# Two weight blocks of the last expert in a place of their own, in a two-layer trunk with a mixture of experts

## The chip, the core and the metric

The kernel runs on one core of one Trainium2 chip. The metric is the time of one execution on the device in microseconds (us): 1340.89 us before the change, the median of 3 runs (1340.61 to 1341.29). Lower is better. All inputs and weights lie in HBM and are float32; the output is written back to HBM.

## What is computed

256 tokens of width 1024 go through two layers. Each layer has a mixer (a gated linear recurrence in the first, chunked attention against shared keys and values in the second), then a mixture of 32 experts, then a gated embedding. The part that the change touches is the mixture:

```python
def hier_moe(h, w_group, b_group, w_expert, b_expert, w_gate, w_up, w_down):
    # top-1 group of 4, then top-2 of its 8 experts: a token goes to 2 of 32 experts
    ...
    def expert_block(args):
        tok, e = args
        xb = t[tok]
        hid = jax.nn.silu(xb @ w_gate[e]) * (xb @ w_up[e])     # (1024, 512) each
        return hid @ w_down[e]                                 # (512, 1024)
    ...

for i in range(2):
    x = x + mixer_i(rmsnorm(x, norm_mix[i]))
    x = x + hier_moe(rmsnorm(x, norm_ffn[i]), ...)
    x = x + (p[i] @ ple_w_proj[i]) * jax.nn.sigmoid(rmsnorm(x, norm_ple[i]) @ ple_w_gate[i])
return rmsnorm(x, final_norm)
```

Each of the matrices w_gate, w_up and w_down of an expert has 2 MB. In a layer that makes 96 blocks of 2 MB, 192 MB, and every one of them is used once.

## The kernel before

**The ring.** `ring` holds 8 slots of 2 MB (128 partitions x 4096 floats). All large weights pass through it, and SyncE (SP) issues their transfers from one queue, in program order, each behind a wait for its slot. In the dense parts (phases a, b and c: the projections ahead of, between and behind the mixtures) slots 0 to 5 take blocks (`DENSE_RING`), slot 6 holds `w_lo` and slot 7 work data (`bench`). In the mixtures all 8 slots take expert blocks.

**Dense products.** They run in three passes over split numbers: ScalarE (`high`) copies a 128x512 piece of a block into `w_hi`, VectorE (`low`) writes the rest into `w_lo`, and TensorE multiplies both with `hT_hi` and `hT_lo`, the split activations. These three buffers, `hT_hi`, `hT_lo` and `w_hi`, lie behind one another and have 8, 8 and 16 KB per partition, 4 MB together. Between the last mixing product (the semaphore `added`) and the first dense block behind the experts nothing reads or writes them.

**The expert phase.** A pass of the loop (a body) handles 8 experts with 24 blocks, and four bodies make a layer (`BODIES`). Block k of a body belongs to expert k // 3 and lies in slot k % 8; the function `expert_slots` says which of an expert's three slots is gate, up and down (gate and up are always neighbours). Expert 7 of a body has gate in block 21 (slot 5), up in 22 (slot 6), down in 23 (slot 7). Experts are counted through a layer here: expert 31 is number 7 of the fourth body, expert 30 number 6, expert 29 number 5.

TensorE's work for an expert: 32 column products with gate and up (L1546; written as one line, two records each in the trace, 64 per expert), once `moe_landed` of both slots is reached (`here`); ScalarE's silu, VectorE's product, a transpose (L1551), ScalarE's copy; the down products (L1564), once the down block has landed; and for every four experts a scatter into `acc` (L1573) and the gather of the next four (L1522).

**SP's order.** Ahead of the experts it issues the blocks 0 to 7 in the order `PREFETCH = (5, 0, 1, 2, 7, 3, 6, 4)`, each behind its slot's last dense use: slot 6 behind `added`, slot 4, the last one, behind `proj_ps`, the embedding products of the routing phase (L1482). Then block k + 8 goes out once block k has been read (`wait_read`: `h_ps` for gate and up, `y_ps` for down). In the fourth body the same for 16 more blocks. Behind it `after_experts` loads the dense blocks, j into slot j, behind the last expert block of that slot; the first is a `ple_w_gate` block. Its first half is split (L389, L398) ahead of the copy of `acc` into `hn` (L594, L895) with which the gated embedding begins.

**Between `added` and expert 0** lies the routing phase: transposes (L1265), router products (L1469), embedding products (L1482) and some thirty small VectorE instructions, whose result starts the loops of all engines.

## Time and profile before

| | us |
|---|---|
| median of 3 runs | 1340.89 |
| the profiled execution | 1341.24 |
| its span, first to last instruction | 1339.4 |
| TensorE busy | 918.8 (69%) |
| TensorE's weight loads | 614.8 (46%) |
| VectorE / ScalarE / GpSimd busy | 352.0 / 348.4 / 13.8 |
| HBM read / written, MB | 455.19 / 1.05 |
| mean granted TensorE clock | 0.877 of full speed |

The profile is of one execution, and its times count from the first instruction. The span is 1.8 us shorter than the execution's own time. Layer 0's expert phase lies between about 180 and 640 us, layer 1's between about 844 and 1303. A row with the engine SPq is the issue of a transfer by SP; its duration is that of the issue alone, which grows when the queue is full, and not that of the transfer. PE is TensorE, DVE VectorE, ACT ScalarE.

### The profile page before, as it was taken

Reading aid. Unit: us, or ns where it says so; the run is one execution under the profiler, and the core shown is the slowest. Engines: PE = TensorE matmul, PEld = TensorE weight load, DVE = VectorE, ACT = ScalarE, POOL = GpSimd, SP = SyncE. Lnnn points to the kernel's source line nnn. Section 1 sums busy time; section 2 is a strip of 40 time slices with the busy share of each in tenths; the row PEclk is TensorE's granted clock in tenths of the full one; section 3 lists DMA queues with packets and bytes.
Section 4 is the critical chain, followed back from the end, with each engine's and each line's share of the span. In section 5 each row is a group of like instructions: output and inputs, shape, how many; then the busy total and the mean of one; then the engine's idle time right before and its main releaser. Section 6 shows DMA issues by size and latency. Waiting matters only on the chain.

```text
span 1339.4 us, 20844 instructions
## 1 busy us (share of the span) xinstructions
PE 918.8 (69%) x8853; PEld 614.8 (46%) x8853; DVE 352.0 (26%) x829; ACT 348.4 (26%) x756; POOL 13.8 (1%) x29
## 2 busy tenths in 40 slices
PE   7998985565656646555979868856665656575666
PEld 6887853242333424333669646533333323242335
DVE  5755431011011101011654464111110111010125
ACT  6654431010011011001755644201101110010026
POOL 1000000000000000000000000000000000000000
PEclk9989999797788888788989879988978889797889
DMA  9833669999999999999974133899999999999981
GB/s 353 303 120 126 249 253 422 422 419 420 419 420 422 418 424 418 420 423 402 323 246 152 70 126 134 326 421 421 416 419 424 421 420 420 420 422 420 422 344 47
DMA packets 82784, 457.73 MB, mean 342 GB/s; under 512 B 9320, under 2 KB 11904, under 8 KB 66304
## 3 DMA queue, kind: packets, MB, share of 16 engines
q1 hardware_dynamic: 79920, 453.37, 84.0%
q10 hardware_dynamic: 2768, 2.88, 0.8%
q8 instruction: 84, 1.38, 0.4%
q14 instruction: 12, 0.10, 0.0%
HBM read 455.19 MB, written 1.05 MB: 341 GB/s over the span
## 4 chain that ended last, share of the span: by engine, by line
PE 46%; DMA 39%; DVE 6%; ACT 3%; issue 3%; SPq 3%; DVEq 0%; ACTq 0%
DMA ring<-in_moe_w_up_dram 36%; PE pb L1546 11%; PE pb L1319 7%; PE pb L1301 7%; PE pb L1522 5%; PE acc L1573 4%; PE pb L1564 4%; PE acc L1338 3%; SPq L428 3%; DMA ring<-in_ple_w_gate_dram 2%; PE pb L1482 1%; PE pb L1611 1%; DVE w_lo L398 1%; DVE hT_lo L911 1%; PE pb L1551 1%
## 5 line engine op out<-in xcount | busy, mean ns | idle before, releaser
L1546 PE MATMUL pb<-ring,work 128*32 128x256 f32 x4096 | 299.9, 457 | 252.1 <-DMA ring<-in_moe_w_up_dram 251.8
L1546 PEld LDWEIGHTS pb<-ring,work 128*32 128x32 f32 x4096 | 164.8, 131 | 381.5 <-issue 335.6
L1129 DVE TENSOR_TENSOR work<-work,pb 128x128 f32<-128x128 f32 x64 | 18.4, 288 | 521.3 <-ACT work L759 521.3
L759 ACT ACTIVATE work<-pb 128x128 f32<-128x128 f32 x64 | 17.8, 278 | 496.8 <-PE pb L1546 496.8
L1564 PE MATMUL pb<-ring,work 128*32 128x256 f32 x2048 | 123.8, 382 | 25.0 <-ACT work L761 25.0
L398 DVE TENSOR_TENSOR w_lo<-ring,w_hi 128x512 fp32r<-128x512 f32 x176 | 114.7, 690 | 68.8 <-ACT w_hi L389 65.1
L389 ACT ACTIVATE w_hi<-ring 128x512 fp32r<-128x512 f32 x176 | 104.7, 631 | 90.2 <-PE pb L1301 40.1
L1134 DVE COPY work<-pb 32x256 f32<-32x256 f32 x128 | 54.3, 424 | 178.4 <-PE pb L1564 177.6
L1564 PEld LDWEIGHTS pb<-ring,work 128*32 128x32 f32 x2048 | 61.6, 109 | 68.6 <-ACT work L761 31.2
L766 ACT ACTIVATE work<-pb 32x256 f32<-32x256 f32 x128 | 47.8, 373 | 134.4 <-PE pb L1564 132.8
L1522 PE MATMUL pb<-work,hn 128*128 128x128 f32 x512 | 65.3, 290 | 16.1 <-issue 16.0
L1522 PEld LDWEIGHTS pb<-work,hn 128*128 128x128 f32 x512 | 64.0, 205 | 26.2 <-issue 25.3
L1573 PE MATMUL acc<-work 128*128 128x512 f32 x128 | 58.7, 601 | 17.3 <-DVE work L1134 17.3
L1319 PE MATMUL pb<-w_hi,hT_hi 128*128 128x512 f32 x160 | 64.6, 404 | 6.3 <-DVE hT_lo L911 2.8
L1319 PE MATMUL pb<-w_hi,hT_lo 128*128 128x512 f32 x160 | 63.3, 396 | 0.0
L1319 PE MATMUL pb<-w_lo,hT_hi 128*128 128x512 f32 x160 | 63.2, 395 | 0.0
L1301 PE MATMUL pb<-hT_hi,w_hi 128*128 128x256 f32 x192 | 55.1, 287 | 4.2 <-ACT hn L660 2.5
L1301 PE MATMUL pb<-hT_hi,w_lo 128*128 128x256 f32 x192 | 55.1, 287 | 0.0
L1301 PE MATMUL pb<-hT_lo,w_hi 128*128 128x256 f32 x192 | 55.0, 287 | 0.0
L1551 PE MATMUL pb<-ident,work 128*128 128x128 f32 x64 | 21.0, 328 | 45.8 <-DVE work L1129 45.8
L1124 DVE TENSOR_TENSOR work<-pb,gains 128x512 f32<-128x512 f32 x32 | 22.1, 692 | 106.2 <-PE pb L1522 106.2
L1573 PEld LDWEIGHTS acc<-work 128*128 128x128 f32 x128 | 23.0, 189 | 47.5 <-ACT work L766 24.5
(227 smaller groups left out, 949.6 us busy)
## 6 DMA issues: line engine op xcount, KB each, us to landing
ring<-in_moe_w_down_dram SPq DMA_DIRECT2D x64, 2048.0 KB, 28.9
ring<-in_moe_w_gate_dram SPq DMA_DIRECT2D x64, 2048.0 KB, 30.8
ring<-in_moe_w_up_dram SPq DMA_DIRECT2D x64, 2048.0 KB, 30.8
ring<-in_a_w_in_dram SPq DMA_DIRECT2D x7, 2048.0 KB, 17.1
ring<-in_ple_w_gate_dram SPq DMA_DIRECT2D x4, 2048.0 KB, 27.9
ring<-in_w_kv_dram SPq DMA_DIRECT2D x4, 2048.0 KB, 27.1
ring<-in_a_w_o_dram SPq DMA_DIRECT2D x2, 2048.0 KB, 18.7
ring<-in_b_w_q_dram SPq DMA_DIRECT2D x2, 2048.0 KB, 20.6
```

The source lines that it names most:

```text
L389: act.activation(w_hi[:, k % SPLIT_BUFS], piece(key, u), ACT.Copy).then_inc(hi_ready, 1)
L398: dve.tensor_tensor(w_lo[:, at], piece(key, u), w_hi[:, at].bitcast(F32), ALU.subtract).then_inc(lo_ready, 1)
L428: sp.dma_start(dst, src).then_inc(moe_landed[layer][s], 16)
L766: act.activation(y_sb[at:at + SLOTS, 256 * g:256 * g + 256], pb[SLOTS * g:SLOTS * g + SLOTS, 3, 0:256], ACT.Copy).then_inc(done[layer], 1)
L1134: last = dve.tensor_copy(y_sb[at:at + SLOTS, 256 * g:256 * g + 256], pb[SLOTS * g:SLOTS * g + SLOTS, 3, 0:256])
L1301: last = pe.matmul(pb[:, banks[m // 2], SEQ * (m % 2):SEQ * (m % 2) + SEQ], w[:, P * m:P * m + P], x_t[:, c], start=c == 0 and m % 2 == 0 ...
L1319: last = pe.matmul(pb[:, banks[t], :], x_t[:, c, P * t:P * t + P], w, start=c == 0 and i == 0, stop=c == NC - 1 and i == 2)
L1338: last = pe.matmul(acc[:, t, BANK * m:BANK * m + BANK], x_t[:, c, P * t:P * t + P], w, start=False, stop=True, skip_group_check=True)
L1522: last = pe.matmul(pb[:, j, P * c:P * c + P], hn[:, t, 4 * j + c], pick[:, t].rearrange("p e s -> p (e s)"), start=t == 0, stop=t == NT - 1)
L1546: last = pe.matmul(pb[SLOTS * g:SLOTS * g + SLOTS, 2, 0:256], xg[:, c, at:at + SLOTS], ring[:, s_gate:s_gate + 2, cut:cut + P], start=c == ...
L1564: last = pe.matmul(pb[SLOTS * g:SLOTS * g + SLOTS, 3, 0:256], hidT[:, SLOTS * c:SLOTS * c + SLOTS], ring[:, s_down, cut:cut + 256], start= ...
L1573: last = pe.matmul(acc[:, t, BANK * j:BANK * j + BANK], pick_gT[:, P * t:P * t + P], y_sb[:, BANK * j:BANK * j + BANK], start=False, stop= ...
```

## The change

A buffer `parked` of 2 x 2 MB is laid over `hT_hi`, `hT_lo` and `w_hi`. SP loads gate and up of expert 31 into it (`load_parked`), behind slot 6's block and ahead of slot 4's. In the fourth body it leaves blocks 21 and 22 out. The dense blocks for slots 5 and 6 wait for that slot's last block which is not parked. On TensorE the fourth body is written out behind a loop of three, with `parked` in the place of the two slots for its last expert, and the waits for landings count 16 less per round for slots 5 and 6.

```diff
--- before.py
+++ after.py
@@ -76,6 +76,8 @@
 PROJ = 10
 DENSE_RING = RING - 2
 W_LO_SLOT, BENCH_SLOT = RING - 2, RING - 1
+PARKED = (BODY_BLOCKS - 3, BODY_BLOCKS - 2)
+PARKED_SLOTS = tuple(k % RING for k in PARKED)
 PIECE = BANK
 PIECES = SLOT // PIECE
 SPLIT_BUFS = PIECES
@@ -129,9 +131,11 @@
         hn = sb("hn", [P, NT, NC, P])
         qT_hi = nc.alloc_sbuf_tensor_at("qT_hi", [P, NC, SEQ], F32R, offset=hn_at)
         qT_lo = nc.alloc_sbuf_tensor_at("qT_lo", [P, NC, SEQ], F32R, offset=xs_at)
+        parked_at = -(-nc.sbuf_base // 32) * 32
         hT_hi = sb("hT_hi", [P, NC, SEQ], F32R)
         hT_lo = sb("hT_lo", [P, NC, SEQ], F32R)
         w_hi = sb("w_hi", [P, SPLIT_BUFS, PIECE], F32R)
+        parked = nc.alloc_sbuf_tensor_at("parked", [P, 2, SLOT], F32, offset=parked_at)
         w_lo = nc.alloc_sbuf_tensor_at("w_lo", [P, SPLIT_BUFS, PIECE], F32R, offset=ring_at + 4 * SLOT * W_LO_SLOT)
         ident = sb("ident", [P, P])
         before = sb("before", [P, P])
@@ -247,6 +251,7 @@
         landed = [sem(f"landed{s}") for s in range(RING)]
         moe_landed = [[sem(f"moe_landed{la}_{s}") for s in range(RING)] for la in range(2)]
         moe_freed = sems("moe_freed")
+        parked_in = sems("parked_in")
         out_done = sem("out_done")
         hi_ready, lo_ready, piece_used = sem("hi_ready"), sem("lo_ready"), sem("piece_used")
 
@@ -427,6 +432,12 @@
                     dst = ring[:, s, :].rearrange("p (c n) -> p c n", c=4)
                 sp.dma_start(dst, src).then_inc(moe_landed[layer][s], 16)
 
+            def load_parked(layer):
+
+                for n, w in enumerate((moe_w_gate, moe_w_up)):
+                    sp.dma_start(parked[:, n], w[layer][EXPERTS - 1].rearrange("(p c) n -> p (c n)",
+                                                                               c=NC)).then_inc(parked_in[layer], 16)
+
             def wait_read(layer, before, k):
 
                 e, s = k // 3, k % RING
@@ -451,12 +462,16 @@
                         else:
                             wait_used(sp, phase, max(j for j in range(len(blocks)) if j % DENSE_RING == slot))
                         load_expert(layer, 0, slot)
+                        if slot == W_LO_SLOT:
+                            load_parked(layer)
                     with sp.Fori(0, BODIES - 1) as i:
                         it = r * BODIES + i
                         for k in range(BODY_BLOCKS):
                             wait_read(layer, it * BODY_E, k)
                             load_expert(layer, i, k + RING)
                     for k in range(BODY_BLOCKS - RING):
+                        if k + RING in PARKED:
+                            continue
                         wait_read(layer, r * EXPERTS + (EXPERTS - BODY_E), k)
                         load_expert(layer, BODIES - 1, k + RING)
                     sp.wait_ge(rounds_ready[layer], 1)
@@ -466,7 +481,9 @@
                 more = sp.value_load(more_i[0:1, layer:layer + 1], min_val=0, max_val=7)
                 for j, src in enumerate(blocks):
                     if j < DENSE_RING:
-                        wait_read(layer, more * EXPERTS + (EXPERTS - BODY_E), BODY_BLOCKS - RING + place[phase, j][0])
+                        s = place[phase, j][0]
+                        wait_read(layer, more * EXPERTS + (EXPERTS - BODY_E),
+                                  max(k for k in range(BODY_BLOCKS) if k % RING == s and k not in PARKED))
                     else:
                         wait_used(sp, phase, j - DENSE_RING)
                     load((phase, j), src)
@@ -1503,17 +1520,21 @@
                 pe.wait_ge(rounds_ready[layer], 1)
                 rounds = pe.value_load(rounds_i[0:1, layer:layer + 1], min_val=1, max_val=8)
                 with pe.Fori(0, rounds) as r:
-                    with pe.Fori(0, BODIES) as i:
-                        it = r * BODIES + i
+                    with pe.Fori(0, BODIES - 1) as i:
                         for b in range(BATCHES):
-                            experts(layer, it, b)
+                            experts(layer, r, i, b, ())
+                    for b in range(BATCHES):
+                        experts(layer, r, BODIES - 1, b, PARKED)
                 return rounds
 
-            def experts(layer, it, b):
+            def experts(layer, r, i, b, resident):
+                it = r * BODIES + i
+                in_body = 16 * BODY_BLOCKS // RING
 
                 def here(slot, k):
 
-                    pe.wait_ge(moe_landed[layer][slot], it * (16 * BODY_BLOCKS // RING) + 16 * (k // RING + 1))
+                    in_round = BODIES * in_body - (16 if slot in PARKED_SLOTS else 0)
+                    pe.wait_ge(moe_landed[layer][slot], r * in_round + i * in_body + 16 * (k // RING + 1))
 
                 pe.wait_ge(pick_ready[layer], it * BATCHES + (b + 1))
                 for j in range(2):
@@ -1535,8 +1556,13 @@
                     first = 3 * e % RING
                     k_of = {(first + n) % RING: 3 * e + n for n in range(3)}
                     at = SLOTS * (e % BATCH_E)
-                    here(s_gate, k_of[s_gate])
-                    here(s_up, k_of[s_up])
+                    both = ring[:, s_gate:s_gate + 2]
+                    if k_of[s_gate] in resident:
+                        both = parked
+                        pe.wait_ge(parked_in[layer], r * 32 + 32)
+                    else:
+                        here(s_gate, k_of[s_gate])
+                        here(s_up, k_of[s_up])
 
                     for c in range(NC):
                         if e % BATCH_E == 0 and c % 4 == 0:
@@ -1544,7 +1570,7 @@
                         for g in range(COLS):
                             cut = BANK * c + P * g
                             last = pe.matmul(pb[SLOTS * g:SLOTS * g + SLOTS, 2, 0:256],
-                                             xg[:, c, at:at + SLOTS], ring[:, s_gate:s_gate + 2, cut:cut + P],
+                                             xg[:, c, at:at + SLOTS], both[:, :, cut:cut + P],
                                              start=c == 0, stop=c == NC - 1, tile_position=(0, SLOTS * g))
                     last.then_inc(h_ps[layer], 1)
                     pe.wait_ge(hid_ready[layer], it * BODY_E + (e + 1))
```

SP's queue ahead of layer 0's expert loop. Before, the last two prefetched blocks are those of slot 6 (behind `added`) and slot 4 (behind `proj_ps`):

```order
L428 DMA ring<-in_moe_w_up_dram 128x4096 [waits o_ps]
L428 DMA ring<-in_moe_w_gate_dram 128x4096 [waits lo_ready]
L428 DMA ring<-in_moe_w_gate_dram 128x4096 [waits added]
L428 DMA ring<-in_moe_w_up_dram 128x4096 [waits proj_ps]
L454 UNCONDITIONAL_BRANCH
```

And changed:

```order
L433 DMA ring<-in_moe_w_up_dram 128x4096 [waits o_ps]
L433 DMA ring<-in_moe_w_gate_dram 128x4096 [waits lo_ready]
L433 DMA ring<-in_moe_w_gate_dram 128x4096 [waits added]
L438 DMA parked<-in_moe_w_gate_dram 128x4096
L438 DMA parked<-in_moe_w_up_dram 128x4096
L433 DMA ring<-in_moe_w_up_dram 128x4096 [waits proj_ps]
L467 UNCONDITIONAL_BRANCH
```

Two transfers without a wait of their own stand between the two.

SP's queue at the end of layer 0's fourth body. Before, the last four expert blocks are down of expert 30, gate and up of expert 31, down of expert 31, then come the dense blocks for slots 0 and 1:

```order
L428 DMA ring<-in_moe_w_down_dram 128x4x1024 [waits h_ps0]
L428 DMA ring<-in_moe_w_gate_dram 128x4096 [waits h_ps0]
L428 DMA ring<-in_moe_w_up_dram 128x4096 [waits y_ps0]
L434 REGISTER_ALU
L428 DMA ring<-in_moe_w_down_dram 128x4x1024 [waits y_ps0]
L463 TENSOR_LOAD rounds_i [waits rounds_ready0]
L440 REGISTER_ALU
L440 COMPARE_AND_BRANCH
L466 TENSOR_LOAD more_i
L466 ISA x2
L434 ISA
L414 DMA ring<-in_ple_w_gate_dram 128x8x512 [waits h_ps0] x2
```

And changed:

```order
L433 DMA ring<-in_moe_w_down_dram 128x4x1024 [waits h_ps0]
L445 REGISTER_ALU
L433 DMA ring<-in_moe_w_down_dram 128x4x1024 [waits y_ps0]
L478 TENSOR_LOAD rounds_i [waits rounds_ready0]
L451 REGISTER_ALU
L451 COMPARE_AND_BRANCH
L481 TENSOR_LOAD more_i
L481 ISA x2
L445 ISA
L419 DMA ring<-in_ple_w_gate_dram 128x8x512 [waits h_ps0] x2
```

Between the down blocks of experts 30 and 31 the two others are gone, with their waits for products of expert 28.

TensorE at the end of layer 0's experts, from the down products of expert 30 to the scatter. Before, this is the end of the loop's body:

```order
L1564 MATMUL pb<-ring,work 32x256 [waits y_act0,y_dve0,moe_landed0_4,hidT_ready0]
L1564 MATMUL pb<-ring,work 32x256 x15
L1546 MATMUL pb<-ring,work 32x256 [waits moe_landed0_6,moe_landed0_5]
L1546 MATMUL pb<-ring,work 32x256 x31
L1550 REGISTER_ALU
L1551 MATMUL pb<-ident,work 128x128 [waits hid_ready0]
L1564 MATMUL pb<-ring,work 32x256 [waits y_act0,y_dve0,moe_landed0_7,hidT_ready0]
L1564 MATMUL pb<-ring,work 32x256 x15
L1573 MATMUL acc<-work 128x512 [waits y_dve0,y_act0]
```

And changed, behind the loop:

```order
L1590 MATMUL pb<-ring,work 32x256 [waits y_act0,y_dve0,moe_landed0_4,hidT_ready0]
L1590 MATMUL pb<-ring,work 32x256 x15
L1562 ISA
L1572 MATMUL pb<-parked,work 32x256 [waits parked_in0]
L1572 MATMUL pb<-parked,work 32x256 x31
L1576 REGISTER_ALU
L1577 MATMUL pb<-ident,work 128x128 [waits hid_ready0]
L1590 MATMUL pb<-ring,work 32x256 [waits y_act0,y_dve0,moe_landed0_7,hidT_ready0]
L1590 MATMUL pb<-ring,work 32x256 x15
L1599 MATMUL acc<-work 128x512 [waits y_dve0,y_act0]
```

The gate/up products read `parked` and wait for `parked_in0`, no longer for the landings in slots 5 and 6; what stands around them is the same.

## Rows read from the trace of the kernel before

**Rows 1.** Windows: us, busy of each engine (x), clock, DMA share, GB/s.
```profile
184.00:624.00 440.00, 264.86 (x3239) 151.13 (x3237) 52.88 (x141) 50.74 (x137) 0.00 (x0) 0.85 1.01 419
848.00:1289.00 441.00, 265.21 (x3237) 151.07 (x3238) 52.87 (x141) 50.74 (x137) 0.00 (x0) 0.86 1.01 419
624.00:637.00 13.00, 9.95 (x100) 5.02 (x101) 1.34 (x4) 1.74 (x5) 0.00 (x0) 0.74 1.03 375
```

**Rows 2.** Waits of all engines: us in total, times, longest.
```profile
PE pb L1546 <- DMA ring<-in_moe_w_up_dram: 251.8, 43, 12.5
```

**Rows 3.** Timeline, PE, layer 0's last experts: start, duration, [idle before <-releaser].
```profile
609.98 3.66 PE L1546 MATMUL pb<-ring,work 128*32 128x256 f32 x64 [1.24 <-DMA ring<-in_moe_w_up_dram]
...
615.04 1.93 PE L1564 MATMUL pb<-ring,work 128*32 128x256 f32 x32 [0.37 <-ACT work L761]
624.89 6.50 PE L1546 MATMUL pb<-ring,work 128*32 128x256 f32 x64 [7.91 <-DMA ring<-in_moe_w_up_dram]
...
632.79 1.93 PE L1564 MATMUL pb<-ring,work 128*32 128x256 f32 x32 [0.37 <-ACT work L761]
635.81 0.67 PE L1573 MATMUL acc<-work 128*128 128x512 f32 x1 [1.08 <-DVE work L1134]
```

**Rows 4.** Timeline, PE, layer 1's last experts.
```profile
1274.07 3.66 PE L1546 MATMUL pb<-ring,work 128*32 128x256 f32 x64 [0.55 <-DMA ring<-in_moe_w_up_dram]
...
1289.01 5.54 PE L1546 MATMUL pb<-ring,work 128*32 128x256 f32 x64 [7.94 <-DMA ring<-in_moe_w_up_dram]
...
1298.98 3.67 PE L1573 MATMUL acc<-work 128*128 128x512 f32 x8 [1.08 <-DVE work L1134]
```

**Rows 5.** Timeline, SP: the DMAs issued in layer 0's last experts.
```profile
586.85 1.43 SPq L428 DMA_DIRECT2D ring<-in_moe_w_gate_dram  x1
...
608.79 0.38 SPq L428 DMA_DIRECT2D ring<-in_moe_w_down_dram  x1
610.61 15.54 SPq L414 DMA_DIRECT2D ring<-in_ple_w_gate_dram  x2
```

**Rows 6.** Chain of waits, end of layer 0's experts: start, us, what.
```profile
610.61 25.93 DMA ring<-in_ple_w_gate_dram
...
639.75 1.24 DVE hn L895
```

**Rows 7.** Timeline, ACT, end of layer 1's experts.
```profile
1299.25 2.19 ACT L389 ACTIVATE w_hi<-ring 128x512 fp32r<-128x512 f32 x4 [0.51 <-DMA ring<-in_ple_w_gate_dram]
```

**Rows 8.** Timeline, SP: the DMAs issued ahead of layer 0's experts.
```profile
150.41 9.54 SPq L428 DMA_DIRECT2D ring<-in_moe_w_gate_dram  x2
176.35 0.33 SPq L428 DMA_DIRECT2D ring<-in_moe_w_up_dram  x1
184.24 0.40 SPq L428 DMA_DIRECT2D ring<-in_moe_w_down_dram  x1
```

**Rows 9.** Timeline, SP: the DMAs issued ahead of layer 1's experts.
```profile
810.03 9.82 SPq L428 DMA_DIRECT2D ring<-in_moe_w_gate_dram  x2
```

**Rows 10.** DMA issues, 150 to 180 us: count, KB, median us to landing.
```profile
ring<-in_moe_w_up_dram SPq DMA_DIRECT2D x1, 2048.0 KB, 9.3
```

**Rows 11.** DMA, 166 to 176 us, in 40 slices of 0.25 us.
```profile
GB/s 393 66 0 0 0 0 0 33 0 0 0 0 0 0 0 0 0 0 0 0 0 0 0 0 0 0 0 0 0 0 0 0 0 0 0 0 0 0 0 0
```

**Rows 12.** Timeline, PE, layer 0's first experts.
```profile
172.63 3.68 PE L1482 MATMUL pb<-ring,work 128*128 128x512 f32 x8
176.36 3.84 PE L1522 MATMUL pb<-work,hn 128*128 128x128 f32 x32
...
187.17 3.64 PE L1546 MATMUL pb<-ring,work 128*32 128x256 f32 x64
```

**Rows 13.** DMA, 826 to 840 us, in 40 slices of 0.35 us.
```profile
GB/s 187 47 0 0 0 0 0 0 0 0 0 0 0 23 0 0 0 0 0 0 0 0 0 0 0 0 0 0 0 0 0 0 0 0 0 0 0 0 0 0
```

**Rows 14.** Timeline, PE: the first row of the loop's second pass, layer 0.
```profile
278.53 5.46 PE L1522 MATMUL pb<-work,hn 128*128 128x128 f32 x32 [2.74 <-issue]
```

**Rows 15.** Timeline, PE, layer 1: the embedding products ahead of the experts.
```profile
834.95 5.63 PE L1482 MATMUL pb<-ring,work 128*128 128x512 f32 x8
```

## The prediction

> **What bounds the kernel now.** I read the share of each stretch first. From 184 to 624 us and from 848 to 1289 us, which is 881 of the 1339.4 us of the span, the DMA engines are busy with a share of 1.01 and move 419 GB/s; TensorE is busy for 265 of 440 us [rows 1]. The waits of all engines say the same from the other side: the one large wait of TensorE is that of the gate/up products for the block of up weights, 251.8 us in 43 pieces [rows 2]. So the two expert phases are a stream of 2 MB weight blocks, and their length is a number of blocks times the time of one.
>
> That time is read at the end of layer 0. The gate/up products of expert 30 start at 609.98, those of expert 31 at 624.89, both the moment their up block lands [rows 3]; between lie three blocks (down of 30, gate and up of 31), so one takes 14.91 / 3 = 4.97 us. Layer 1 gives (1289.01 - 1274.07) / 3 = 4.98 us [rows 4], and 2.097 MB at 419 GB/s give 5.0.
>
> Next I asked how the stream begins and ends, since a block taken out of it is worth its time only if neither end is pinned by something else. Its end: expert 31's down block is issued at 608.79, and the first dense block (`ple_w_gate`) at 610.61 [rows 5]; the chain of waits goes through that dense block, 25.93 us from issue to landing, into the splitting and the copy at 639.75 [rows 6]. So in layer 0 the stream is still the bound one block beyond the experts. In layer 1 the two are close: the dense block lands at 1299.25 [rows 7], the scatter starts at 1298.98 [rows 4], and the copy waits for the scatter. Its beginning: block 8 is issued at 184.24 [rows 8], the moment expert 0's gate/up products have read slot 0. Before it there is a hole. The block for slot 6 goes out at 150.41 + 9.54 = 159.95 us (its issue waits for `added`), and slot 4's only at 176.35, when the embedding products have left the slot [rows 8]. In layer 1 slot 6 goes at 810.03 + 9.82 = 819.85 [rows 9].
>
> **The change part by part.**
>
> *Two blocks leave the stream.* Gate and up of expert 31 (blocks 21 and 22 of the last body) are gone from the SP queue, in both layers: 2 x 4.97 = 9.94 us per layer, 19.9 in all, if the rest stays as it is. Step by step at the end of layer 0: block 20 (down of 30) lands at 609.98 + 4.97 = 614.95 as before; block 23 lands behind it at 619.9 instead of 629.9; the dense block at 636.54 - 9.94 = 626.6. Expert 31's gate/up products need nothing from the stream any more. They follow expert 30's down products at 615.04 + 1.93 = 617.0 and, without an idle stretch ahead, run as expert 30's did: start to down products 5.06 us (609.98 to 615.04), so the down products start at 622.0, for which block 23 is there since 619.9. From there 635.81 - 632.79 = 3.02 us to the scatter: 625.0 instead of 635.81, that is 10.8 earlier [rows 3]. What is late next is the dense block, 9.94 earlier, so the copy at 639.75 comes at 629.8. Layer 1: expert 30 starts at 1274.07, so expert 31's scatter comes at 1274.07 + 5.06 + 1.93 + 5.06 + 3.02 = 1289.1 instead of 1298.98, 9.8 to 9.9 earlier; the dense block at 1289.3. I take 9.94 for each layer.
>
> *Does the stream stay full?* Block 23 still waits for expert 29's down products, as before, and goes out at 608.79 [rows 5]. Ahead of it then lie only the rest of block 19 (1.2 us) and block 20 (4.97): 6.2 us of work, where before two more blocks lay between. A block alone in the queue lands 9.3 us after its issue at most [rows 10], of which 4.97 are its own, so up to 4.3 us of latency against 6.2 us of cover (5.5 in layer 1, where block 19 lands right after the issue). Cost zero, at worst nothing above 0.5 us per layer. The dense blocks behind it go into slots 0 and 1, which expert 29's gate/up products have read before its down products.
>
> *Two blocks enter the hole.* They are queued behind slot 6's block and need 9.94 us. In layer 0 slot 6's data end at about 166.5, and then the DMA engines move nothing till 176: 37 of 40 slices of 0.25 us are at 0, one has 33 GB/s [rows 11]. That is a hole of 176.35 - 166.5 = 9.85 us against a need of 9.94: the parked pair ends about 176.5, and slot 4's block, issued at 176.35, finds the engines free by the time its own latency is over. It took 9.3 us and landed at 185.6 [rows 10]; expert 1 starts at 187.17 [rows 12]. Even 1.5 us later it would delay nobody, and a late expert 1 would not move block 8, which hangs on expert 0. In layer 1 the hole is from 826.7 to 840 and beyond, 13 us or more [rows 13]. Cost zero.
>
> *What lies in the hole on the path.* From the last mixing product to expert 0 runs the routing, which sets when block 8 is issued, microsecond for microsecond. It now runs beside a full DMA queue for 10 us more. It has no transfer of its own; what it can wait for is its code. The profile does not show code loading under load there; the nearest row is TensorE's start of a new pass of the expert loop under a full queue, 2.74 us of idle with "issue" as its reason [rows 14]. At the first entry, with the queue idle, there is none: the gather products start at 176.36, right behind the embedding products (172.63 + 3.68) [rows 12]. Bounds: 0 and 2 x 2.74 = 5.5 us for both layers. I take 0, the nearer of the two by what is executed: straight code, and a loop entered for the first time.
>
> *TensorE's program.* The last of four passes is written out behind the loop, and the waits for landings take one or two register operations more per expert. They stand ahead of waits for landings that last 0.5 to 12.5 us [rows 2 to 4] and are hidden. Uncovered they would cost what a step of the queue costs, some hundredths of a us, where experts 0 to 2 run without a wait. One jump back per layer goes. The Trainium skill (Runtime: NRT & Kernel Launch, Instruction fetch mechanics) says that a taken branch out of the fetched window costs a fetch before execution goes on; with [rows 14] the trace agrees, 2.74 us. By that rule the written-out pass starts 2.74 us earlier in each layer, and 1315.5 would be the time (rival C); the path runs through the stream there, and TensorE waits for blocks soon after.
>
> *Clock.* The four dense and routing stretches are moved by 10 or 20 us, and the granted clock in them is not the same in the two layers: the same eight embedding products took 3.68 us in layer 0 [rows 12] and 5.63 in layer 1 [rows 15]. Such a stretch can fall either way: bounds -3 and +3 us, taken 0.
>
> **Sum.** 1341.24 (the profiled execution's time: span 1339.4 and 1.8 around it) - 19.9 = 1321.3. The median of the runs, 1340.89, lies 0.35 lower: 1321.0.
>
> **The rivals.**
>
> *A, the routing pays a part.* Each layer's routing or loop entry waits once for code, at the price of [rows 14]: 1321.0 + 5.5 = 1326.5. For it: the only such waits in the trace lie under a full queue. Against it: that start follows a jump back, and the straight code under a full queue waits for blocks and for the other engines' results alone [rows 3, 4].
>
> *B, layer 0's hole is too small.* Need and hole are equal within 0.1 us. If slot 4's block came so late that expert 1 and with it the slots freed by it starved the stream by the two blocks, layer 0 would win nothing: 1331. Against it: block 8 hangs on expert 0, and the blocks 8 to 10 are 15 us of work ahead of block 11, the first that waits for expert 1.
>
> *C, more is won.* The start of the last pass is on the path after all, and its 2.74 us go in each layer; or a stretch gets the better clock: 1321.0 - 5.5 = 1315.5. Against it: the stall stands ahead of an expert whose successors wait up to 7.9 us for their blocks [rows 3, 4].
>
> *D, slower.* One mechanism: code loading queues behind the parked transfers in the routing phase. With three blocks queued ahead of it at 160 us (slot 6 and the pair, 3 x 4.97 = 14.9 us) a fetch in the straight code between 160 and 176 us would wait out the queue, expert 0 and block 8 would start up to 14.9 us later in each layer, and 2 x (14.9 - 9.94) = +9.9 gives 1350.8. It decides from a stall above 9.94 us per layer. Against it speaks [rows 14]: with five blocks queued (25.93 us from issue to landing [rows 6]) the stall is 2.74 us and not 20. The Trainium skill (DMA: Bandwidth & Descriptors, Queues, rings and completion order) has each DMA engine go round-robin over the queue rows, a packet at a time; by that a code fetch on a queue of its own doesn't wait out the weights, and D would be worth nothing.
>
> *E, nothing moves.* Something other than the stream sets the end of the phase, and the blocks were hidden: 1341. Against it [rows 2, 3, 6].
>
> **How the numbers follow.** Forecast 0.77, A 0.09, B 0.04, C 0.05, D 0.03, E 0.02. Within 0.2% (2.7 us) is what a measurement here can't tell from no change. Forecast, A, B and C are all faster by more than that: 0.95; same 0.02; slower 0.03. The forecast's own range is 1318 to 1324; with A and the near side of C the range for 8 in 10 is 1317 to 1327.
>
> **What would show it.** In the profile after: DMA share about 1 from 166 to 176.5 us; block 8 issued at 184 to 185; expert 31's gate/up products directly behind expert 30's down products, 3.7 us long and with no wait for DMA; the dense block landing at 626 to 627; the last scatter at about 1279 (1289.1 less the 9.94 of layer 0); 62 gate and 62 up transfers into the ring and 2 of each into the parked buffer. Wrong would be: a wait of TensorE or SP between 160 and 184 us that is longer than before, a gap in the DMA's 1.0 after 608, or the products in the parked buffer waiting for it.

## The result: 20 us faster, as forecast, by a path that was off in two places

The changed kernel takes 1320.01 us, the median of 4 runs (1318.09 to 1321.59), against 1340.75 us before in the same comparison (4 runs). The ratio is 0.9851, 95% interval 0.9832 to 0.987; 1340.75 x 0.0149 = 20.0 us, with an interval of 17.4 to 22.5. The forecast was 1321.0 from 1340.89, with 1317 to 1327 as its range.

The profiled execution took 1321.44 us with a span of 1319.3, 20.1 less than before. Its stretches, read as in [rows 1] (us, then busy time of each engine with its number of records, granted clock, DMA share, GB/s); the first is the routing phase of layer 0:

```profile
160.00:182.00 22.00, 20.36 (x160) 14.64 (x164) 10.80 (x45) 12.29 (x23) 2.85 (x1) 1.00 0.93 375
184.00:614.00 430.00, 258.87 (x3205) 148.35 (x3204) 51.71 (x138) 49.48 (x134) 0.00 (x0) 0.86 1.01 418
838.00:1269.00 431.00, 263.97 (x3205) 151.95 (x3206) 51.87 (x139) 49.72 (x134) 0.00 (x0) 0.86 1.01 417
```

The expert phases run at the same rate as before; by how much they are shorter, the table below says. The routing phase, in which the DMA engines moved next to nothing for 10 us [rows 11], now has a DMA share of 0.93 (0.48 in the same window before). The large wait is still there, 9 us smaller than in [rows 2], with two waits fewer:

```profile
PE pb L1572 <- DMA ring<-in_moe_w_up_dram: 242.6, 41, 12.5
```

SP's queue ahead of the experts, layer 0 and layer 1 (start, duration of the issue), to be read against [rows 8] and [rows 9]:

```profile
159.00 0.43 SPq L438 DMA_DIRECT2D parked<-in_moe_w_gate_dram  x1
159.48 0.43 SPq L438 DMA_DIRECT2D parked<-in_moe_w_up_dram  x1
175.34 0.33 SPq L433 DMA_DIRECT2D ring<-in_moe_w_up_dram  x1
183.23 0.40 SPq L433 DMA_DIRECT2D ring<-in_moe_w_down_dram  x1
```

```profile
809.83 0.43 SPq L438 DMA_DIRECT2D parked<-in_moe_w_up_dram  x1
830.15 0.33 SPq L433 DMA_DIRECT2D ring<-in_moe_w_up_dram  x1
837.75 0.39 SPq L433 DMA_DIRECT2D ring<-in_moe_w_down_dram  x1
```

The pair goes out right behind slot 6's block (158.96 us). Slot 4's block follows 16.4 us after slot 6's and block 8 another 7.9 us later, both as before. The pair's landing times, from issue, in the DMA view of 155 to 190 us:

```profile
parked<-in_moe_w_gate_dram SPq DMA_DIRECT2D x1, 2048.0 KB, 12.5
parked<-in_moe_w_up_dram SPq DMA_DIRECT2D x1, 2048.0 KB, 16.9
```

159.48 + 16.9 = 176.4 us is where the second one lands; the forecast had about 176.5. Expert 1 starts without a wait for its blocks at 186.16, which answers to 187.17 in [rows 12]. TensorE at the end of layer 0, against [rows 3]:

```profile
609.24 3.66 PE L1572 MATMUL pb<-ring,work 128*32 128x256 f32 x64 [0.99 <-DMA ring<-in_moe_w_up_dram]
...
614.31 1.93 PE L1590 MATMUL pb<-ring,work 128*32 128x256 f32 x32 [0.37 <-ACT work L778]
616.06 3.64 PE L1572 MATMUL pb<-parked,work 128*32 128x256 f32 x64
...
621.11 1.93 PE L1590 MATMUL pb<-ring,work 128*32 128x256 f32 x32 [0.37 <-ACT work L778]
624.12 3.67 PE L1599 MATMUL acc<-work 128*128 128x512 f32 x8 [1.08 <-DVE work L1151]
```

And at the end of layer 1, against [rows 4]:

```profile
1263.93 3.66 PE L1572 MATMUL pb<-ring,work 128*32 128x256 f32 x64 [0.76 <-DMA ring<-in_moe_w_up_dram]
...
1270.75 3.64 PE L1572 MATMUL pb<-parked,work 128*32 128x256 f32 x64
...
1278.82 3.67 PE L1599 MATMUL acc<-work 128*128 128x512 f32 x8 [1.08 <-DVE work L1151]
```

Expert 31's products (L1572 with `parked`) stand directly behind expert 30's down products, have no wait, and take 3.64 us where they took 6.50 and 5.54.

With one landmark per stretch the 20.1 us of the span come out as follows. "Changed by" is what the stretch that ends there gained or lost.

| landmark | before | after | shift | changed by |
|---|---|---|---|---|
| block 8 issued, layer 0 | 184.24 | 183.23 | -1.01 | -1.01 |
| expert 30 starts, layer 0 | 609.98 | 609.24 | -0.74 | +0.27 |
| scatter starts, layer 0 | 635.81 | 624.12 | -11.69 | -10.95 |
| copy behind it (L895, now L912) | 639.75 | 627.83 | -11.92 | -0.23 |
| block 8 issued, layer 1 | 848.21 | 837.75 | -10.46 | +1.46 |
| expert 30 starts, layer 1 | 1274.07 | 1263.93 | -10.14 | +0.32 |
| scatter starts, layer 1 | 1298.98 | 1278.82 | -20.16 | -10.02 |

From block 8 to the copy layer 0 won 10.9 us, layer 1 to its scatter 9.7. The first row is not the change's: slot 6's block already goes out 0.99 us earlier (158.96 against 159.95), and up to there the two kernels do the same. So two executions differ by 1 us in their first 160. The +1.46 between the layers is in the main the clock: the transposes behind the gated embedding of layer 0 took 3.55 us, and 1.97 before. In both TensorE had idled for 2.50 us just before, waiting for VectorE. After, and before:

```profile
661.09 3.55 PE L1292 MATMUL pb<-ident,hn 128*128 128x128 f32 x16 [2.50 <-DVE hn L918]
```

```profile
673.60 1.97 PE L1275 MATMUL pb<-ident,hn 128*128 128x128 f32 x16 [2.50 <-DVE hn L901]
```

The windows around them, after and before, read as in [rows 1], show a granted clock of 0.57 (near TensorE's lower level of 1.2 GHz) and of 1.00 (the upper one, 2.4 GHz):

```profile
661.00:665.00 4.00, 3.55 (x16) 3.15 (x16) 0.03 (x1) 0.26 (x1) 0.00 (x0) 0.57 1.08 313
```

```profile
673.00:676.00 3.00, 1.97 (x16) 1.73 (x16) 0.54 (x1) 0.52 (x2) 0.00 (x0) 1.00 1.08 299
```

The second profile of the changed kernel (`e9_changed_again`) has them at 3.33 us; the one with layer 0 alone has them at 1.97, so it need not come with the change. That second profile also shows how firm such a table is: from block 8 to the scatter of layer 1 it takes 439.64 us where the first takes 441.07, with the same kernel, and before it was 450.77.

### The profile page after: what moved, and what is told of

Its sections match the earlier page's. It is cut to its first block, busy times and chain, and to the rows that moved or that the text cites. A ratio compares the mean times of both kernels' runs of the same rounds, so it can differ in the third digit from the quotient of the medians.

```text
span 1319.3 us, 20846 instructions
## 1 busy us (share of the span) xinstructions
PE 908.7 (69%) x8853; PEld 612.7 (46%) x8853; DVE 351.8 (27%) x829; ACT 348.2 (26%) x756; POOL 13.6 (1%) x29
## 4 chain that ended last, share of the span: by engine, by line
PE 45%; DMA 39%; DVE 6%; SPq 4%; ACT 3%; issue 3%; DVEq 0%; ACTq 0%
DMA ring<-in_moe_w_up_dram 36%; PE pb L1572 11%; PE pb L1336 8%; PE pb L1318 7%; PE pb L1543 4%; PE pb L1590 4%; SPq L433 3%; PE acc L1355 3%; PE acc L1599 3%; DMA ring<-in_moe_w_down_dram 2%; DMA ring<-in_ple_w_gate_dram 1%; PE pb L1637 1%; PE pb L1499 1%; DVE hT_lo L928 1%; PE pb L1577 1%
## 5 line engine op out<-in xcount | busy, mean ns | idle before, releaser
L1572 PE MATMUL pb<-ring,work 128*32 128x256 f32 x3968 | 285.4, 450 | 243.1 <-DMA ring<-in_moe_w_up_dram 242.6
L1572 PEld LDWEIGHTS pb<-ring,work 128*32 128x32 f32 x3968 | 157.2, 129 | 365.5 <-issue 320.9
L1590 PE MATMUL pb<-ring,work 128*32 128x256 f32 x2048 | 123.8, 382 | 26.9 <-ACT work L778 26.9
L1590 PEld LDWEIGHTS pb<-ring,work 128*32 128x32 f32 x2048 | 63.0, 109 | 69.0 <-ACT work L778 26.8
L1543 PE MATMUL pb<-work,hn 128*128 128x128 f32 x512 | 65.1, 290 | 11.0 <-issue 10.9
## 6 DMA issues: line engine op xcount, KB each, us to landing
ring<-in_a_w_in_dram SPq DMA_DIRECT2D x7, 2048.0 KB, 16.9
ring<-in_w_kv_dram SPq DMA_DIRECT2D x4, 2048.0 KB, 25.7
```

The lines of the kernel that those rows point to most:

```text
L1543: last = pe.matmul(pb[:, j, P * c:P * c + P], hn[:, t, 4 * j + c], pick[:, t].rearrange("p e s -> p (e s)"), start=t == 0, stop=t == NT - 1)
L1572: last = pe.matmul(pb[SLOTS * g:SLOTS * g + SLOTS, 2, 0:256], xg[:, c, at:at + SLOTS], both[:, :, cut:cut + P], start=c == 0, stop=c == NC ...
L1590: last = pe.matmul(pb[SLOTS * g:SLOTS * g + SLOTS, 3, 0:256], hidT[:, SLOTS * c:SLOTS * c + SLOTS], ring[:, s_down, cut:cut + 256], start= ...
```

## The experiments

Theory 1 is the prediction's: the expert phase is a stream of blocks that is bound by the DMA engines, and the change moves two blocks per layer from the stream into a hole in which these engines idle. Three parts of it can be refuted: that TensorE's written-out pass has no share in the gain, that the hole takes the pair for nothing, and that the stream is bound right up to where the blocks are missing. All gains below are the ratio times the time before.

### TensorE's part alone

```diff
-PARKED = (BODY_BLOCKS - 3, BODY_BLOCKS - 2)
+PARKED = ()
...
-                        if slot == W_LO_SLOT:
-                            load_parked(layer)
```

> Only TensorE's part of the change: the fourth body is written out behind a loop of three, and nothing is parked; the ring carries all 96 blocks of a layer. Theory 1 (the stream of blocks is the bound, and each block that leaves it is worth 4.97 us): no change, within 1 us of the time before, about 1340.7. Rival C of the prediction (the start of the last pass is on the path): 2 x 2.74 = 5.5 us faster, about 1335.3; the pair itself would then be worth 5 us less than the 20 measured.

Measured: ratio 1.0007 (0.9996 to 1.0018), 1339.51 against 1339.33 us. The idle time of TensorE's gather products with "issue" as its reason, that is, without a releaser in the profile (us in total, times, longest), before and with the pass written out:

```profile
PE pb L1522 <- issue: 16.0, 6, 2.7
```

```profile
PE pb L1541 <- issue: 11.2, 4, 3.0
```

Two stalls are gone, one per layer, with 4.8 us of them, and the time has not moved. So the stall of a pass's start is real, the written-out pass does without it, and it lies off the path: TensorE comes earlier to a block that isn't there yet. Rival C falls.

### Each layer alone

```diff
+PARKED_IN = (PARKED, ())        # layer 0 alone; ((), PARKED) for layer 1 alone
...
-                        if slot == W_LO_SLOT:
+                        if slot == W_LO_SLOT and PARKED_IN[layer]:
```

(and `PARKED_IN[layer]` in the place of `PARKED` in SP's `continue`, in the waits of the dense blocks and in the call of the written-out pass; `here` counts 16 less only in a layer that parks)

> The pair is parked in layer 0 alone. Theory 1: 10.0 to 10.9 us faster than before, about 1330.3: the traces show the copy behind layer 0's experts 10.9 us earlier, counted from block 8's issue. Rival B (layer 0's hole is as long as the pair needs and no longer, so its gain is small and layer 1 carries the 20 us): 0 to 3 us faster, 1338 or more. If part of layer 0's gain is lost between the layers (the transposes ahead of the q/k/v products took 3.57 us at the lower clock instead of 1.98), some 9.3 us faster.

> The pair is parked in layer 1 alone. Theory 1: 9.7 us faster than before (the scatter comes 9.7 us earlier, counted from block 8's issue), about 1331.0, and the gains of this run and of the one with layer 0 alone add up to that of the full change, 20. Rival B: 17 us or more faster.

Measured: layer 0 alone 0.9929 (0.9912 to 0.9946), 9.5 us; layer 1 alone 0.9927 (0.9914 to 0.994), 9.8 us. The sum is 19.3 against the 20.0 of the full change, within the intervals. Layer 0's hole, which is as long as its pair needs, does as much as layer 1's, which is longer. Rival B falls. The 10.9 us that the trace counts for layer 0's experts do not stand out in the time; the interval of this run reaches from 7.2 to 11.8 us.

### The pair in the stream and not in the hole

```diff
                         load_expert(layer, 0, slot)
-                        if slot == W_LO_SLOT:
-                            load_parked(layer)
+                    load_parked(layer)
```

> The same pair, issued behind slot 4's block and not ahead of it, so its transfer lies in the stream and not in the hole; all else as in the changed kernel. Theory 1 (the gain is the hole's: two blocks are moved from where the DMA engines are bound to where they idle): most of it goes. The pair displaces some 2.9 us of idle DMA time between slot 4's block and block 8 in each layer and delays the stream by 7.1, so 2.8 us per layer stay, with up to 0.9 more at the end where expert 31 needs no landing: 1333.5 to 1336. Rival (the gain is made at the end, where expert 31's products no longer wait for a landing, wherever the pair was fetched): 1320 as in the changed kernel.

Measured: ratio 0.9961 (0.9948 to 0.9973), 5.2 us faster than before, where the change has 20.0. The last expert runs from `parked` in this kernel too. SP's queue ahead of layer 0's experts, and expert 30's gate/up products at the end of the layer:

```profile
173.30 0.33 SPq L433 DMA_DIRECT2D ring<-in_moe_w_up_dram  x1
173.67 0.43 SPq L438 DMA_DIRECT2D parked<-in_moe_w_gate_dram  x1
174.15 0.43 SPq L438 DMA_DIRECT2D parked<-in_moe_w_up_dram  x1
181.19 0.40 SPq L433 DMA_DIRECT2D ring<-in_moe_w_down_dram  x1
```

```profile
614.37 3.66 PE L1571 MATMUL pb<-ring,work 128*32 128x256 f32 x64
```

From block 8 to expert 30 it takes 614.37 - 181.19 = 433.2 us, and 609.24 - 183.23 = 426.0 in the changed kernel: 7.2 us more, for which 7.1 were expected (layer 1: 433.7 against 426.2). So where the pair is fetched decides: three quarters of the gain are the hole's. What stays agrees with what was expected of the idle time of the DMA engines ahead of block 8, 2.8 us per layer, which the pair still fills.

### The hole's price: the pair for nothing, and the pair twice

The first kernel fetches the pair as the change does, but the products read the ring, which carries all blocks:

```diff
-PARKED = (BODY_BLOCKS - 3, BODY_BLOCKS - 2)
+PARKED = ()
+LAST = (BODY_BLOCKS - 3, BODY_BLOCKS - 2)
...
                     if k_of[s_gate] in resident:
-                        both = parked
                         pe.wait_ge(parked_in[layer], r * 32 + 32)
-                    else:
-                        here(s_gate, k_of[s_gate])
-                        here(s_up, k_of[s_up])
+                    here(s_gate, k_of[s_gate])
+                    here(s_up, k_of[s_up])
...
-                        experts(layer, r, BODIES - 1, b, PARKED)
+                        experts(layer, r, BODIES - 1, b, LAST)
```

> The parked pair is fetched as in the changed kernel, and TensorE waits for it ahead of expert 31, but the ring carries all 96 blocks and the products read the ring: 4 MB more per layer in the hole, nothing less in the stream. Theory 1: the hole takes it, 0 to 1 us from before, about 1341. Rival A (the routing phase pays 2.74 us per layer): 1346.

Measured: ratio 0.9997 (0.9986 to 1.0007). 8 MB more are fetched, in the two holes, and cost nothing. Block 8 is issued 24.3 us behind slot 6's block here too. The second kernel fetches the pair twice, ahead of slot 4's block:

```diff
                         if slot == W_LO_SLOT:
                             load_parked(layer)
+                            sp.wait_ge(parked_in[layer], r * 64 + 32)
+                            load_parked(layer)
...
-                        pe.wait_ge(parked_in[layer], r * 32 + 32)
+                        pe.wait_ge(parked_in[layer], r * 64 + 64)
```

> The changed kernel with the parked pair fetched twice in each layer, the second time once the first has landed, ahead of slot 4's block. It doubles the suspected cost: traffic in the routing phase, and slot 4's block late. Theory 1: the routing phase does not feel it, block 8 is issued at 183 as before (layer 1: 838); slot 4's block lands some 9 us later in layer 0 and 4 in layer 1, the stream begins that much later less the idle 2.9 us, and the time is 1320.4 + 8.4 + 3.6 = about 1332. Rivals A and D (code loading queues behind the parked transfers): block 8 itself is issued 3 us or more later in each layer, and the time is above 1338.

Measured: 1333.01 us, ratio 0.9941 (0.9924 to 0.9957), so 7.9 us faster than before and some 12 slower than the changed kernel. SP's queue in layer 0 (the first row is the second pair's first block, issued when the first pair has landed), then TensorE at expert 1 and at expert 30:

```profile
175.30 0.33 SPq L438 DMA_DIRECT2D parked<-in_moe_w_gate_dram  x1
...
176.15 1.48 SPq L433 DMA_DIRECT2D ring<-in_moe_w_up_dram  x1
182.16 0.40 SPq L433 DMA_DIRECT2D ring<-in_moe_w_down_dram  x1
```

```profile
193.96 5.82 PE L1574 MATMUL pb<-ring,work 128*32 128x256 f32 x64 [8.69 <-DMA ring<-in_moe_w_up_dram]
```

```profile
616.46 3.66 PE L1574 MATMUL pb<-ring,work 128*32 128x256 f32 x64 [0.57 <-DMA ring<-in_moe_w_up_dram]
```

Block 8 is issued at 182.16, 24.3 us after slot 6's block; before it was 184.24 - 159.95 = 24.3 as well. The routing phase does not feel a full queue, and with the traffic-only kernel's 0.9997 rivals A and D fall. What pays is expert 1, which waits 8.69 us for slot 4's block, and with it the stream: from block 8 to expert 30 434.3 us, 8.3 more than in the changed kernel, for which 8.4 were expected. In layer 1 it is 5.6 us and not the 3.6 expected; that term was too small. So the hole has an end: what is queued in it beyond slot 4's issue is paid for nearly in full.

### One block: the last expert's down block

```diff
-PARKED = (BODY_BLOCKS - 3, BODY_BLOCKS - 2)
+PARKED = (BODY_BLOCKS - 1,)
...
-                    here(s_down, k_of[s_down])
+                    w_down_at = ring[:, s_down]
+                    if k_of[s_down] in resident:
+                        w_down_at = parked[:, 0]
+                        pe.wait_ge(parked_in[layer], r * 16 + 16)
+                    else:
+                        here(s_down, k_of[s_down])
```

(and `load_parked` fetches the down block alone, and expert 31's gate/up products read the ring)

> One block is parked in each layer instead of two, and it is expert 31's down block; its gate and up come through the ring. Naive count of blocks: 4.97 us per layer, 9.9 us faster, about 1331. What the traces say of the end: the products of expert 31 wait for its up block (block 22), and the down block lands behind it, so taking the down block out moves nothing ahead of those products; what follows them (silu, transpose, down products) already takes longer than the 4.97 us in which block 23 lands. Layer 0 then gains at most the 0.3 us by which the dense block was later than the scatter, layer 1 nothing: within 1 us of before, about 1340.2.

Measured: ratio 0.9999 (0.999 to 1.0008). One block less per layer and no gain at all. Expert 31 in layer 0:

```profile
623.53 6.51 PE L1567 MATMUL pb<-ring,work 128*32 128x256 f32 x64 [7.89 <-DMA ring<-in_moe_w_up_dram]
...
634.65 3.67 PE L1599 MATMUL acc<-work 128*128 128x512 f32 x8 [1.07 <-DVE work L1150]
```

Its gate/up products wait 7.89 us for their up block, as the 7.91 of [rows 3]. That block is block 22, and block 23, the one taken out, stood behind it. A block is worth its 4.97 us only to what waits behind it in the stream, and behind block 23 hardly anything on the path did: in layer 0 before, the dense block held the copy back by less than 0.3 us beyond the scatter's end (635.81 + 3.67 = 639.48, the copy at 639.75).

### Another expert's pair

```diff
-PARKED = (BODY_BLOCKS - 3, BODY_BLOCKS - 2)
+PARKED = (12, 13)
...
-w[layer][EXPERTS - 1]
+w[layer][EXPERTS - 4]
...
-                        wait_read(layer, r * EXPERTS + (EXPERTS - BODY_E), k)
+                        wait_read(layer, r * EXPERTS + (EXPERTS - BODY_E), k - RING if k in PARKED else k)
```

(and 16 less in the wait for a landing, for the blocks of the fourth body that follow in the two slots)

> The pair parked is gate and up of expert 28 (blocks 12 and 13 of the fourth body) and not of expert 31; the number of blocks in the stream is that of the changed kernel. Theory 1: the stream is full up to the last block, so it does not matter which two leave it: 9.9 us per layer, about 1321. It lacks what expert 31 wins by running without an idle stretch ahead (3.64 us and not 5.5), and expert 31's products wait for block 22 as before. Rival (the pair must be that of the last expert, as only there a wait for a landing is taken from the path): most of the 20 us gone, 1335 or more.

Measured: 1319.46 us, ratio 0.9851 (0.9836 to 0.9866), the change's own ratio. The two kernels were then run side by side, on one chip:

> The changed kernel once more, on the same chip as the next run, to compare the two places of the pair. Theory 1: 19 to 21 us faster than before, ratio 0.985. In the stream of its profile a dip of some 2 us between expert 29's end and block 23's data in both layers, which costs nothing, as TensorE's chain through experts 30 and 31 ends last.

> The pair of expert 28 parked, once more, beside the changed kernel. Theory 1: the same time within 1 us; the dip at the layer's end is not there, since blocks 21 and 22 lie in the queue ahead of block 23 again, and expert 31 waits for its up block some 6 us. If the dip costs its 1.8 us per layer, this kernel is 3 us faster than the changed one; if expert 31's idle start costs its 1.9 us on top of the stream, it is 3 us slower.

Measured: 0.9851 (0.9835 to 0.9867) for the changed kernel, 0.9843 (0.9829 to 0.9856) with expert 28's pair. The two can't be told apart, and neither of the two prices of 3 us that were named is seen alone; from block 8 to the scatter, both layers together, the changed kernel takes 440.99 + 439.64 us in these profiles and the other 441.86 + 440.12. The DMA engines' busy share (in tenths) and GB/s from 595 to 625 us, in 40 slices of 0.75 us, in the changed kernel, and the GB/s with expert 28's pair (its first profile):

```profile
DMA  9999999998999998544979999999999999999999
GB/s 393 459 415 437 415 415 459 393 481 344 442 377 377 426 481 360 240 208 202 284 262 377 410 415 388 415 421 380 404 404 396 391 396 385 412 369 385 390 382 385
```

```profile
GB/s 464 382 415 470 410 377 437 475 431 431 415 415 459 339 431 399 426 426 415 415 380 391 371 407 393 396 401 396 388 388 382 407 369 380 391 391 388 385 390 393
```

The changed kernel has a dip, lowest from the 17th slice to the 21st, 607 to 611 us. With expert 28's pair it isn't there, and the last expert's products wait for their up block again, 6.26 us:

```profile
612.60 6.16 PE L1573 MATMUL pb<-ring,work 128*32 128x256 f32 x64 [6.26 <-DMA ring<-in_moe_w_up_dram]
...
623.19 3.67 PE L1600 MATMUL acc<-work 128*128 128x512 f32 x8 [1.08 <-DVE work L1151]
```

So it need not be the last expert's pair: another one, nine blocks further ahead in the stream, does as well. No third pair was tried. The last expert's own pair spares the idle stretch (its products take 3.64 us and not 6.16), and the dip that comes with it delays no landing, as the next section shows. No version beat the change by more than the noise.

## Why the prediction was right, and where it was off

*The bound and the price of a block.* 2 x 4.97 us per layer, 19.9, against 20.0 measured. The rate is the same in the shorter phases, and the runs of each layer alone add up. With the down block alone the count of blocks fails, as it would have to: the price holds only for what stands in front of a landing on the path.

*The hole.* Cost taken as zero. It is: ratio 0.9997 with the traffic alone, the pair landed at 176.4 (forecast 176.5), expert 1 had no wait. The near equality of hole and need in layer 0, on which rival B stood, did no harm: even with the pair fetched twice the price there was 8.3 us for two blocks of 4.97.

*The routing phase.* Taken as zero, with bounds of 0 and 5.5 us, the upper one from the stall at a pass's start [rows 14]. It is zero: from slot 6's block to block 8 it takes 24.3 us in layer 0 with the queue idle (before), full for 17 us (the change, and the traffic alone), and full but for some 2 us (the pair twice); in layer 1 it is 28.4 to 28.5 us in all four. (In the profile with layer 0 alone it is 25.7: there eight embedding products took 5.38 us and not 3.68, at a granted clock of 0.86 from 166 to 175 us, where the changed kernel had 1.00.) The Trainium skill (Runtime: NRT & Kernel Launch, Instruction fetch mechanics) says that a taken branch out of the fetched window costs a fetch before execution goes on; the runs agree, as the stall goes with the jump (6 of them before, 4 with the pass written out), and the routing phase's straight code beside a full queue shows none.

*Does the stream stay full: this step missed.* The prediction set 6.2 us of queued work ahead of block 23 against at most 4.3 us of latency, and concluded that the stream stays full. It did not. SP issued block 20 and then could issue nothing till expert 29's down products were done:

```profile
585.88 22.81 SPq L433 DMA_DIRECT2D ring<-in_moe_w_down_dram  x2
610.15 5.44 SPq L419 DMA_DIRECT2D ring<-in_ple_w_gate_dram  x2
```

(two issues in the first row, the second, block 23's, at its end, 608.3). The GB/s above fall to about half; between 605 and 613 us the mean is 324 instead of 421 GB/s, (421 - 324) / 421 x 8 = 1.8 us of stream. That is the "gap in the DMA's 1.0 after 608" which the prediction had named as a sign of being wrong.

What failed is the cover of 6.2 us, and the trace shows how. It records each of the sixteen additions to a block's landing semaphore, one for each part of the block. Block 20's came in two halves: eight between 607.5 and 608.4 us, eight between 612.3 and 614.1. Half of the DMA engines ran a block ahead of the other half. Their packets show it too: those of a down block are 4 KB long and those of gate and up 16 KB, and from 602.5 to 606.5, with gate and up of expert 30 still on their way, 200 of the packets are block 20's, 0.82 of 1.64 MB:

```profile
DMA packets 256, 1.64 MB, mean 410 GB/s; under 512 B 6, under 2 KB 6, under 8 KB 206
```

So the half that was ahead began to run out 0.8 us before block 23 was issued, and idled until that block's first data; the other half had block 20 till 612 and later. The latency was not the fault: block 23's first eight parts landed at 615.8 to 616.4, 7.5 to 8.1 us after the issue. Less the 4.97 of the transfer that is an estimated 2.5 to 3.1 us of latency, under the 4.3 that were allowed. And it cost nothing, because a block counts as landed with its last part, and those came from the half that never ran dry: block 23 was complete at 619.3 (forecast 619.9). Cost zero was right, by luck: the prediction had not seen the two halves. Layer 1 has the same picture, block 20's halves at 1262.1 to 1263.0 and 1266.9 to 1268.8, block 23 issued at 1263.2.

*What is late next in layer 0: this step missed too.* The prediction named the dense block (626.6) and put the copy at 629.8, 9.94 us earlier. The chain of waits now has no dense block in it; it runs from expert 30's landing through TensorE's products and the scatter to the copy:

```profile
577.93 31.17 DMA ring<-in_moe_w_up_dram
...
609.24 3.69 PE pb L1572 x64
...
624.12 3.69 PE acc L1599 x8
...
627.83 1.24 DVE hn L912
```

The copy came 10.9 us earlier (counted from block 8), which is the 10.8 that the prediction had worked out for the scatter and then set aside. The dense block was there at 624.6 already, 2.0 us ahead of its forecast. Of these, 0.7 are the shift that stood in this execution before the end (the first rows of the table), and 1.4 lie in the trace of before: there fifteen of the dense block's sixteen parts had landed by 635.14 and the last came alone at 636.54. The changed kernel has no such straggler. The prediction took one execution's accident for the bound. In the kernels with the pass written out, with layer 1 alone and with the traffic alone, whose layer 0 still streams all 96 blocks, the copy waits for the scatter; with the pass written out:

```profile
636.70 1.22 DVE L910 COPY hn<-acc 128x1024 f32<-128x1024 f32 x1 [0.77 <-PE acc L1597]
```

Layer 1 was as worked out in the first profile, 9.7 us against 9.8 to 9.9; in the second it is 450.77 - 439.64 = 11.1, so one profile does not fix it better than that.

*The clock.* Bounds of 3 us either way, taken as zero; the profile shows +1.5 between the layers. The runs of the changed kernel lie within 3.5 us of each other, and the transposes took 3.55 and 3.33 us in its two profiles and 1.97 in that with expert 28's pair, so such stretches fall differently from one execution to the next.

The mechanism, blocks moved out of a bound stream into a hole, was right, and so was the price of a block. That the sum came within 1 us of the median is in part luck: at the end of layer 0 the change won 1.0 us more than was counted, the clock took back 1.5 in the profiled execution, and the interval of the gain is 5 us wide.

## What to carry to other kernels

Where a phase is a stream at the rate of the DMA engines, bytes cost what they cost only while that stream runs: look for a stretch ahead of it in which the engines idle, and for buffers that are dead in it, and fetch there. How much fits is set by the dead buffer and by the hole, and in layer 0 the two end together: 9.85 us of hole for a pair that needs 9.94, and the pair fetched a second time was paid for nearly in full. Before counting blocks, ask which landing ends the phase: a block behind that landing is worth nothing, whatever its size, and a block fetched once the stream has begun is worth little. A stall that vanishes (here 2.4 us at a pass's start) is no gain as long as the engine then waits longer for the next block.

## What the runs showed of the hardware beyond that

The sixteen parts of a block do not keep step. Early in layer 0 they landed together: all sixteen of block 8 between 191.3 and 191.6 us, in the trace of before. At the layer's end, in the same trace, eight parts of block 20 landed from 608.3 to 609.3 us and the other eight from 613.2 to 614.9, a whole block later, while the rate was full (421 GB/s from 605 to 613 us). What drives the two halves apart was not tried. As long as several blocks are queued this costs nothing that shows. When the queue runs short, the half that is ahead runs dry first: in both profiles of the changed kernel, and in both layers, the rate falls to between half and three quarters for some 4 us though a transfer is outstanding all the time. So the work queued ahead of a transfer covers its latency on all engines only if it is counted from the engines that are furthest ahead; the time at which a block is complete hangs on those that are furthest behind.
